# Retention input projections as seven block products per pair of weight units

## The diff under test

For each pair of input units except the first two pairs of head 0, the 1024 x 256 weights and the activations are cut into 2 x 2 blocks and multiplied with seven products instead of eight. Each product is 12 matmuls of 260 columns, over 512 rows of weights. VectorE forms four sums of 512 columns in place in the raw weights; each of the seven blocks is split by itself, four blocks ahead. At the layer's start VectorE forms four block sums of the activations, which are split too. ScalarE copies partial results out of PSUM after P1, P6, P7 and P4, VectorE makes three combinations out of PSUM with what was copied. P1, P6, P7 and P4 of a pair accumulate in one bank, each after the copy of the one before it. Attention matmuls run behind the third product (`mid1`) and the fifth (`mid2`) of a pair, and between pairs. Buffers are laid out anew; in the feed-forward, three blocks move to buffers of their own (`e_h`, `e_l`), and the split of the second down-projection unit waits for the last product.

```diff
+SPLIT_ORDER = ("P1", "P2", "P5", "P6", "P7", "P4", "P3")
+RUN_ORDER = ("P1", "P2", "P6", "P5", "P7", "P4", "P3")
...
+        def feed_hi(act, stage, n):
+            i, k, name, slots = RET_EVENTS[n]
+            act.wait_ge(S["mm"], marks.plain0[stage] + freed_at(slots, n))
+            if name in (None, "P1"):
+                act.wait_ge(*arrived(stage, i, k))
+            elif name == "P3":
+                act.wait_ge(*arrived(stage, i, k + 1))
+            elif name != "P2":
+                act.wait_ge(*marks.here(stage, i)("tq", 4 * (k // 2) + dict(P5=1, P7=2, P6=3, P4=4)[name]))
+            C.activation(ret_block(w_h, n), ret_raw(stage, n), ACT.Copy).then_inc(S["w_hi"], 1)
+        def feed_lo(dve, stage, n):
+            i, k, name, _ = RET_EVENTS[n]
+            dve.wait_ge(S["w_hi"], marks.plain0[stage] + n + 1)
+            V.tensor_tensor(ret_block(w_l, n), ret_raw(stage, n), ret_block(w_h, n).bitcast(F32), ALU.subtract
+                            ).then_inc(S["w_lo"], 1)
+            if name not in ("P1", "P2", "P5", "P6"):
+                return
...
+            V.tensor_tensor(quarter(stage, i, k, to), quarter(stage, i, k, to), quarter(stage, i, k, other), ALU.add
+                            ).then_inc(S["tq"], 1)
...
                 # ScalarE
+                    def pair(k, mid1=(), mid2=()):
...
+                        snap("P1", one[:, 0:HALF], k)
+                        feed()
+                        feed()
+                        snap("P6", two[:, 0:HALF], k + 1)
+                        for step in mid1:
+                            step()
+                        feed()
+                        feed()
+                        snap("P7", two[:, HALF:T], k + 1)
+                        feed()
+                        for step in mid2:
+                            step()
+                        act.wait_ge(*ret_mark("mm", stage, i, k, "P4"))
...
                 # VectorE
+                    def pair(k, mid1=(), mid2=()):
...
+                        feed()
+                        dve.wait_ge(*ret_mark("mm", stage, i, k, "P2"))
+                        combine(one[:, 0:HALF], 2, 1, ALU.add)
+                        feed()
+                        for step in mid1:
+                            step()
+                        feed()
+                        feed()
+                        combine(two[:, HALF:T], 3, 3, ALU.subtract)
+                        feed()
+                        for step in mid2:
+                            step()
+                        feed()
+                        dve.wait_ge(*ret_mark("mm", stage, i, k, "P3"))
+                        combine(two[:, 0:HALF], 3, 2, ALU.subtract)
+                        feed()
...
                 # TensorE
+                def product(i, k, name, bank, fresh):
+                    n = SPLIT_AT[i, k, name]
+                    pe.wait_ge(*ret_mark("w_lo", stage, i, k, name))
...
+                    for c in range(4):
+                        M.matmul(out, wh[:, c], hi[:, c], start=fresh and c == 0, stop=False, skip_group_check=True)
+                        M.matmul(out, wh[:, c], lo[:, c], start=False, stop=False, skip_group_check=True)
+                        mm = M.matmul(out, wl[:, c], hi[:, c], start=False, stop=c == 3, skip_group_check=True)
+                    mm.then_inc(S["mm"], 1)
...
+                    product(i, k, "P1", own, True)
+                    pe.wait_ge(*at("pd", 3 * q - 2))
+                    product(i, k, "P2", 2, True)
+                    pe.wait_ge(*at("pa", 4 * q + 1))
...
+                    product(i, k, "P6", own, False)
+                    for step in mid1:
+                        step()
+                    pe.wait_ge(*at("pd", 3 * q))
+                    product(i, k, "P5", 3, True)
+                    pe.wait_ge(*at("pa", 4 * q + 2))
+                    product(i, k, "P7", own, False)
+                    for step in mid2:
+                        step()
+                    pe.wait_ge(*at("pa", 4 * q + 3))
+                    product(i, k, "P4", own, False)
+                    pe.wait_ge(*at("pd", 3 * q + 2))
...
+                    product(i, k, "P3", 3, False)
...
-                    unit(i, 6)
-                    values(1, ())
-                    scores(0, ("kn_lo", 2))
-                    scores(1, ("kn_lo", 4))
-                    unit(i, 7)
+                    pair(i, 6, [lambda: values(1, ()), lambda: scores(0, ("kn_lo", 2))], [lambda: scores(1, ("kn_lo", 4))])
...
             # feed-forward, its last pair, ScalarE
-                split_hi(act, "down" + stage[4:], 0, 1)
                 silu_late(n - 1)
+                act.wait_ge(*marks.product(stage, n - 1, "P3"))
+                split_hi(act, "down" + stage[4:], 0, 1)
```

More of the change, by code:

```diff
@@ L152, with ret_events, freed_at @@
 RET_PLACE = {unit: n for n, unit in enumerate(RET_UNITS)}
+SPLIT_ORDER = ("P1", "P2", "P5", "P6", "P7", "P4", "P3")
+LAST_FEEDS = {14: 1, 15: 2, 16: 1}
+RUN_ORDER = ("P1", "P2", "P6", "P5", "P7", "P4", "P3")
+def ret_events():
+    events, ran, block = [], {}, 0
+    for i, k in RET_UNITS:
+        if i == 0 and k < 4:
+            ran[i, k, None] = len(events)
+            events.append((i, k, None, ((0, 1), (2, 3))[k % 2]))
+        elif k >= 12:
+            if (i, k) == (RH - 1, 16):
+                block = 0
+            ran[i, k, None] = len(events)
+            events.append((i, k, None, (block % 4,)))
+            block += 1
+        elif k % 2 == 0:
+            for n, name in enumerate(SPLIT_ORDER):
+                ran[i, k, name] = len(events) - n + RUN_ORDER.index(name)
+                events.append((i, k, name, (block % 4,)))
+                block += 1
+    return events, ran
+RET_EVENTS, RAN_AT = ret_events()
+SPLIT_AT = {event[:3]: n for n, event in enumerate(RET_EVENTS)}
+def freed_at(slots, before):
+    last = {}
+    for event in RET_EVENTS[:before]:
+        for slot in event[3]:
+            last[slot] = RAN_AT[event[:3]] + 1
+    return max(last[slot] for slot in slots)
 class Marks:
@@ L167, in __init__ @@
             unit += passes * units
-            plain += passes * units if kind_of(stage) != "fast" else 0
+            plain += {"fast": 0, "ret": len(RET_EVENTS)}.get(kind_of(stage), passes * units)
             for n, per in self.per(stage).items():
@@ L192, in plain @@
     def plain(self, stage, i, k):
+        if kind_of(stage) == "ret":
+            return self.plain0[stage] + SPLIT_AT[i, k, None]
         return self.plain0[stage] + self.place(stage, i, k)
@@ L331, in trunk @@
         gate_h, gate_l = view(rr, 11360, VC, T), view(rr, 4160, VC, T)
[L332 to L335, removed]
+        raw, q_f, k_f, sg = view(rf, 0, 4, T), view(rf, 2080, 2, T), view(rf, 3120, 2, T), view(rf, 4160, 4, T)
+        mask = sg[:, 3, 0:SEQ]
+        st = st_t[:].rearrange("p (r d e) -> p r d e", r=4, d=KC)
+        sf = view(sf_t, 0, KC, RV)
+        sr = s_tmp[:].rearrange("p (s c t) -> p s c t", s=4, c=4)
+        ret_h, ret_l = ([view(part, j * 4 * HALF, 4, HALF) for j in range(3)] + [whole_x[:, 0:4, HALF:T]]
+                        for part, whole_x in ((sr_h, x_h), (sr_l, x_l)))
         am = q_f
@@ L665, in head_constants, with mask_in @@
                         pool.dma_start(hc(i, 8, 12), head(gains, i)).then_inc(S["head_in"], 16)
+                def mask_in(i):
+                    if i:
+                        pool.wait_ge(*marks.here(stage, i - 1)("gate_lo", 5))
+                    pool.dma_start(mask, head(A["decay"], i)).then_inc(S["mask_in"], 16)
                 def state_in(i, b):
@@ L851, in ret, with feed, sum_hi @@
             def ret(stage):
-                at0 = marks.here(stage)
+                at0, pre = marks.here(stage), marks.here("pre" + stage[3:])
                 act.wait_ge(*at0("x_lo", 0))
                 act.wait_ge(*at0("x_hi", 0))
+                fed = iter(range(2, len(RET_EVENTS)))
+                def feed():
+                    feed_hi(act, stage, next(fed))
+                def sum_hi(j):
+                    act.wait_ge(*pre("ss", j))
+                    C.activation(ret_h[j - 1], sr[:, j - 1], ACT.Copy).then_inc(S["ss_hi"], 1)
+                for j in (2, 1, 3):
+                    sum_hi(j)
+                act.wait_ge(*pre("ss", 4))
                 C.activation(x[:], x[:], ACT.Copy, scale=ALPHA).then_inc(S["xs"], 1)
@@ L872, in raw_v @@
[L872 to L878, removed]
+                        C.activation(halves(raw[:, k]), acc[k % 2], ACT.Copy,
+                                     scale=1.0 if k < 2 else RK ** -0.5).then_inc(S["pa"], 2)
@@ L932, in tail @@
                             gate_hi(i - 1, 4)
[L934 to L945, removed]
+                    if i == 0:
+                        lead(0)
+                        feed()
+                        lead(1)
+                        feed()
+                        qk_hi(0)
+                        lead(2)
+                        feed()
```

(150 more changed lines are left out.)

282 lines of the change are left out of this document (149 added, 133 removed).

## What the kernel has to compute

```python
D_MODEL, SEQ, RET_HEADS, RET_KEY_DIM, RET_VAL_DIM = 1024, 512, 4, 256, 512
def retention_mixer(x, s0, pos, w_in, norm_g, w_out):
    q, k, v, g = jnp.split(x @ w_in, [hk, 2 * hk, 2 * hk + hv], axis=-1)
    q = rope(q.reshape(b, l, RET_HEADS, RET_KEY_DIM), pos).astype(F32)
    k = rope(k.reshape(b, l, RET_HEADS, RET_KEY_DIM), pos).astype(F32) * (RET_KEY_DIM ** -0.5)
    ...
    o, s_fin = retention_chunked(q, k, v, s0.astype(F32))
    ...
    y = (jax.nn.silu(g.astype(F32)) * o).astype(x.dtype) @ w_out
    return y, s_fin
```

## The kernel as it stood

| what | value |
|---|---|
| measured | 3129.19 us, median of 3 |
| profiled execution | 3135.14 us, span 3133.5 us |
| mean granted TensorE clock | 0.971 |
| TensorE matmul busy | 2976.5 us, 95%, 22655 matmuls |
| VectorE busy | 2024.7 us, 65%, 3062 instructions |
| ScalarE busy | 1248.3 us, 40%, 1881 instructions |
| GpSimd busy | 209.2 us, 7% |
| chain that ended last | TensorE 88%, VectorE 6%, ScalarE 3%, issue 2% |

### Its profile

The page is one execution under the profiler, slowest core; times in us unless marked ns, Lnnn a source line. Parts: engine busy times, 40 slices in busy tenths (PEclk is TensorE's granted clock), DMA queues, the critical chain, the costliest instruction groups (busy, mean ns, idle before and its releaser), DMA issues.

```text
span 3133.5 us, 54106 instructions
## 1 busy us (share of the span) xinstructions
PE 2976.5 (95%) x22655; PEld 2798.6 (89%) x22655; DVE 2024.7 (65%) x3062; ACT 1248.3 (40%) x1881; POOL 209.2 (7%) x342
## 2 busy tenths in 40 slices
PE   7999998999996999998898899999999999899998
PEld 7898996899996999987798799999989989699998
DVE  4555554868577957767886485857555555585766
ACT  3332332535343634443343153534523333253543
POOL 0102111000000000011011100000021110100000
PEclk9999999999997999998998999999999999899999
DMA  6344443233331333332122323333343433323332
GB/s 154 128 126 158 128 138 115 79 102 103 95 88 41 87 96 101 97 97 59 48 75 87 123 68 102 102 95 101 96 157 120 157 129 112 128 75 99 105 99 63
DMA packets 492948, 323.77 MB, mean 103 GB/s; under 512 B 29723, under 2 KB 469275, under 8 KB 492698
## 3 DMA queue, kind: packets, MB, share of 16 engines
q1 hardware_dynamic: 465906, 230.14, 26.3%
q0 software_dynamic: 26800, 90.18, 8.2%
HBM read 275.90 MB, written 44.82 MB: 102 GB/s over the span
## 4 chain that ended last, share of the span: by engine, by line
PE 88%; DVE 6%; ACT 3%; issue 2%; DMA 0%; POOL 0%; DVEq 0%; SPq 0%; ACTq 0%; POOLq 0%
PE ps L522 46%; PE ps L2728 8%; PE ps L2730 8%; PE ps L2729 8%; PE ps L572 2%; PE ps L2223 2%; PE ps L573 2%; PE ps L574 2%; PE ps L553 2%; PE ps L2355 2%; PE ps L2345 1%; DVE wf L2137 1%; ACT w_h L493 1%; DVE wf L2185 1%; PE ps L2820 1%
## 5 line engine op out<-in xcount | busy, mean ns | idle before, releaser
L522 PE MATMUL ps<-rr,w_h 128*128 128x260 f32 x3968 | 638.4, 283 | 2.2 <-DVE w_l L499 1.1
L499 DVE TENSOR_TENSOR w_l<-w_raw,w_h 128x1024 fp32r<-128x1024 f32 (+2 forms) x312 | 336.7, 1079 | 391.8 <-ACT w_h L493 390.6
L522 PEld LDWEIGHTS ps<-rr,w_h 128*128 128x128 f32 x3968 | 544.0, 189 | 4.1 <-issue 3.0
L493 ACT ACTIVATE w_h<-w_raw 128x1024 fp32r<-128x1024 f32 (+2 forms) x312 | 293.4, 941 | 481.0 <-PE ps L522 443.4
L522 PE MATMUL ps<-x_h,w_h 128*128 128x260 f32 x2016 | 419.7, 290 | 9.0 <-DVE w_l L499 7.5
L522 PE MATMUL ps<-x_h,w_l 128*128 128x260 f32 x2016 | 407.9, 284 | 0.0
L522 PE MATMUL ps<-x_l,w_h 128*128 128x260 f32 x2016 | 407.7, 284 | 0.0
L522 PE MATMUL ps<-rr,w_l 128*128 128x260 f32 x1984 | 400.2, 283 | 0.0
L2728 PE MATMUL ps<-x_h,w_h 128*128 128x260 f32 x1280 | 362.5, 283 | 5.7 <-ACT wf L1229 5.7
L2729 PE MATMUL ps<-x_l,w_h 128*128 128x260 f32 x1280 | 361.5, 282 | 0.0
L2730 PE MATMUL ps<-x_h,w_l 128*128 128x260 f32 x1280 | 361.0, 282 | 0.0
(11 more groups left out here) (330 smaller groups left out, 5070.6 us busy)
## 6 DMA issues: line engine op xcount, KB each, us to landing
w_raw<-in_ffn_w_in SPq DMA_DIRECT2D x176, 512.0 KB, 4.1
w_raw<-in_ret_w_in SPq DMA_DIRECT2D x96, 512.0 KB, 3.9
out<-wf POOLq DMA_DIRECT2D x72, 512.0 KB, 3.3
wf<-in_state_ret POOLq DMA_DIRECT2D x64, 512.0 KB, 5.6
w_raw<-in_ffn_w_out SPq DMA_DIRECT2D x64, 512.0 KB, 4.3
w_raw<-in_ret_w_out SPq DMA_DIRECT2D x64, 256.0 KB, 2.8
w_raw<-in_dsa_w_in SPq DMA_DIRECT2D x27, 512.0 KB, 3.9
w_raw<-in_ffn_w_out SPq DMA_DIRECT2D x32, 384.0 KB, 4.0
```

The costliest lines, as they stand in the source:

```text
L493: C.activation(whole(stage, k, half_of(w_h, n)[:, 0:m]), landed(stage, k, n, m), ACT.Copy).then_inc(S["w_hi"], 1)
L499: V.tensor_tensor(whole(stage, k, half_of(w_l, n)[:, 0:m]), landed(stage, k, n, m), whole(stage, k, half_of(w_h, n)[:, 0:m].bitcast(F32)), ...
L522: mm = M.matmul(ps[:, 2 * (n % 2) + b, 0:HALF], lhs[:, c, :], rhs[:, c, cols], start=(c == 0 and term == 0), stop=(c == cs - 1 and term == 2))
```

## On the chip

The kernel now needs 5.2% more time.

The changed kernel takes 3290.95 us (3284.27 to 3305.45, four runs) against 3129.41 us: ratio 1.052, 95% interval 1.0484 to 1.0557, so 161.5 us slower. Its profiled execution took 3288.84 us, span 3286.4 us.

What follows compares the result with a forecast made beforehand. TensorE bounds the retention stretches; its 63 us saving would be lost to VectorE's 93 us a head plus 10% waits, costing 1 to 2 us a head, some 10 us over six full heads: 3140 us, range 3080 to 3195.

Steps and rivals of the forecast that it cites:

- The saving: Input-unit pairs: seven products take 84 matmuls instead of 96, on 22 pairs in each of two layers: 528 matmuls, 63 us.
- 93 us on VectorE: Head outside its output units: VectorE's work after the change, 54 - 15 + 54 us, against TensorE's 92.4 us.
- 124.0 us: Period of one head before the change, with VectorE busy for 65 us of it.
- the added work: VectorE per head outside output units: six pairs at 9.0 us each come, twelve splits of 1.225 us go.
- it no longer hides: Head outside its output units: VectorE's 93 us no longer fit behind TensorE's 92.4 us.
- 101 and 92.4: TensorE's us per head outside its output units, before and after taking off the 8.6 us saved.
- The 10%: VectorE's waits for products and ScalarE's copies: if 10%, 102 to 103 us instead of 101 outside a head's output units.
- The first heads: First heads of the layers: expected to gain a little, no size given.
- The feed-forward boundaries: Later weight splits at feed-forward boundaries: expected to cost a few us.
- The other side: Attention matmuls and output-unit slack absorb VectorE's lag; TensorE keeps two thirds of 63 us: 3088 us; faster by over 0.2%: 0.38.

## Review

### Why the prediction was right in direction and wrong in size

**Main cause.** The change is slower because TensorE waits at block products for short ScalarE copies of partial results, which stand in program order behind attention steps that wait for something else, and because its clock halves after such waits. Before these products TensorE waited 102.5 us for 28 copies and 12.7 us for a VectorE combination. By the start times of all matmuls of the two retention layers it has 62 us less to do, waits 174 us more and loses about 40 us more to half clock. Shown by reordering alone: with the same 54638 instructions, the roundings and state steps of ScalarE moved behind the copies and VectorE's rotation behind two splits, the kernel took 3177.93 us instead of 3290.95. That is 113 of the 161.5 us lost.

**The saving.** The forecast of 528 matmuls, 63 us, was right: the count fell from 22655 to 22127, and the start times show 62 us less work.

**VectorE's work.** The forecast put 93 us on VectorE outside a head's output units and 11 us in them, 104 together; 104.4 us were measured. The sum is right by luck, since two errors cancel. A head was taken as 124.0 us long with VectorE busy for 65, but the two lines that gave 124.0 are the second step of one head (330.59) and the first of the next (454.61). From first to first (325.94) it is 128.7 us, with VectorE busy for 69.5. And the added work, put at 39 us, came to 34.9. TensorE's time outside the output units was then 105.7 us, and 97.1 without the saved matmuls, not 101 and 92.4: over a head VectorE's 93 us fit. Only in the first three pairs do they not: there VectorE was busy 43.1 us, and TensorE needs an estimated 40.4 (44.7 before, less 36 matmuls of 0.12). So "it no longer hides" holds for that part of a head. The sums have a price by themselves: with the order mended, leaving out the weight sums, which took VectorE's busy time from 2293.9 to 2187.8 us, brought 3177.93 down to 3141.22 us. How much of these 37 us is VectorE's load, and how much the step that ScalarE's split no longer waits for, was not told apart.

**The step that failed** is "If those waits come to 10%, a head takes 102 to 103 us instead of 101 outside its output units". The whole head took 146.8 us, so 124 us outside the 23 us of output units: 33% above VectorE's 93 us, not 10%. The 10% rested on no row. The forecast let VectorE's busy time, plus a share for its waits, set the time of a head; VectorE in fact stood idle for 29% of the head and ScalarE for 60%. What decided was which step stands ahead of which: P6 waited 3.9 us for a 0.37 us copy of P1, since ScalarE first had to round queries that VectorE was still rotating. That is to be seen by walking the three engines' orders through the second pair side by side. The four blocks that are split ahead help nothing there, because P6, P7 and P4 add onto a bank that must first be copied.

**The clock was no term of the sum.** The granted clock was 1.00 in a head before and 0.94 after (0.86 over the first three pairs), which cost about 40 us over the two layers. It also hides in the page's first line: TensorE was busy 2986.2 us after 2976.5, with 528 matmuls fewer.

**First heads and boundaries.** The first heads were expected to gain a little. From the layer's first projection matmul to the first input unit of the second head they took 109.7 us instead of 98.3 in the first retention layer and 119.7 instead of 102.1 in the last; their third pair had the longest wait for a copy, 7.4 us, in both layers. The feed-forward boundaries were expected to cost a few us; outside the two retention layers the kernel moved by less than 1 us (152.9 us more over the whole span, 153.1 more in the two layers).

**The other side**, 3088 us if the attention matmuls and the output units absorbed VectorE's lag, failed for the same reason: each of these waits holds a product until a copy in the same pair is made, and the rest of a head behind its first three pairs, output units included, gave nothing back: it took 85.1 us instead of 84.0.

**What stays open.** With the copies, roundings, state steps and rotation reordered and the weight sums left out, the layers still hold 53 us more waits and 18 us more half clock than the kernel before. Part of these waits stand before attention matmuls that wait for VectorE (state updates, and the sample rows whose statistics the reordering moved back); the rest was not taken apart. Whether a full order for this arithmetic gets below 3129 us was not tried.

### What to carry to other kernels

When a product is made to accumulate onto a bank that another engine must copy first, every step ahead of that copy in the copying engine's program joins TensorE's path: walk the orders of all engines through one pair and ask of each short copy what the instruction before it waits for. Sums of busy time show whether work fits, not whether it waits; here VectorE's sum for a head came out within 1 us, if by luck, and the time was still off by 151 us. Take the period of a loop from the same occurrence of a step: one head here holds four that look alike. Moving one step often only moves the wait to another product (three times in this series), so judge a reordering by the sum of waits over all products.

### What the runs showed of the hardware that was not expected

TensorE's clock fell to half (1.2 of 2.4 GHz) after short waits. In the second pair of one head TensorE was busy without a break from 448.5 to 451.6 us at a granted clock of 1.00, with matmuls 0.12 us apart; it then waited 3.91 us for a copy, and from 455.5 to 458.5 us the granted clock was 0.51 and the matmuls stood 0.22 us apart. The Trainium skill, page "TensorE: Matmul & The Clock Gate", section "A second HAM failure mode: psum-queue depth-cycling", describes TensorE in another kernel idling often between groups of matmuls and swinging between the two rates; the trace agrees, with a granted clock of 0.86 over the first three pairs.

The same program order did not cost the same in both layers: 612.2 us in the first retention layer, 640.9 in the last, where the kernel before had 547.4 and 552.6. The wait before P6 of the third pair was 3.1 us in every head but the first of the first layer and 6.1 us in every head but the first of the last. Why the two layers settle differently was not isolated.
